# A hybrid decoder layer on one Trainium2 core: half of the mixer's output weights stay on chip for the last four tiles, and the row buffers that they take are given back late

## The chip, the cores and the metric

The kernel runs on one core of one Trainium2 chip. The metric is the device time of one execution in microseconds; lower is better. The time of before is the median of three runs, 3575.12 us.

## The reference

One decoder layer over 1024 tokens of width 1024. A projection feeds two token mixers, an RWKV-7 recurrence and a causal convolution; their outputs go through 512 x 1024 weights each, are gated and added. Then every token picks 128 experts (8 heads of 16) by product keys, and each expert is one row of a table `u` and one of a table `v`:

```python
h = h + (g_r * (y_rwkv @ rwkv_w_o) + g_c * (y_conv @ conv_w_o)) @ w_out
c = rms_norm(h)
idx, gates = top 16 of every head's key products of (c @ peer_w_q)
coef = gates * gelu(einsum('cd,ced->ce', c, u_tab[idx]))     # 128 rows of u for each token
h = h + einsum('ce,ced->cd', coef, v_tab[idx])               # and 128 rows of v
out = rms_norm(h + sigmoid(rms_norm(h) @ w_gate) * (p @ w_proj))
```

## The kernel before

All is float32. The tokens are eight tiles of 128 (NT = 8). The main loop has **turns** t = 0 to 9 of 128 **slots** s each. Every engine's program is written out slot by slot, in the same order on each, with semaphores between them; no engine reorders its own work. A slot number over the whole loop is g = 128 t + s.

In slot s of turn t these things stand next to each other:

- GpSimd issues one gather of 128 rows of `u` (L979, for dot s of tile t) and one of 128 rows of `v` (L987, for the token V_LAG = 140 slots back). A gather fills a buffer of 128 x 1024 float32, 512 KB (0.524 MB).
- VectorE takes the dot product of the `u` rows with the tile's tokens (`dot`, L2222), which frees that buffer.
- TensorE adds the `v` rows of one token, weighted by its coefficients (`add_tokens`, L1311), which frees that buffer.
- `front(t + 1, s)` does a piece of the next tile's mixers: the recurrence in slots 20 to 65, the **mixing** from slot MIX_AT = 66 on (the products with `w_c`, the convolution's output weights, and `w_r`, the recurrence's; the gates; then the product with `w_out` in slots 90 to 97), the queries and top-k after it.
- In turns 1 to 3, up to g = 445, TensorE also computes the projection of the last four tiles of tokens (`late_product`, L1399), whose inputs lie in the four buffers `e_late` and whose weights lie in `e_v`'s fifth one.

Which buffers the gathers use is decided by `gather_rows` from g alone, always the one free longest: U_FIRST is the four `e_u` buffers, V_FIRST four of `e_v`. From MORE_AT = 448 (turn 3, slot 64) U_LATER adds two of `e_late` (six in all) and V_LATER adds the fifth `e_v` and the other two of `e_late` (seven). LENT names two more buffers that `v` may use for part of a turn, in turns 1 to 3 alone: the gate buffer `e_gt` and the buffer `e_x` of the layer's input. In `row_free` GpSimd waits until the last user of the buffer is done; as it issues in order, whatever it waits for holds back all gathers behind.

SyncE issues all other transfers, in order. `front` on SyncE issues for each tile the gates, the input x, and at slot 66 and after it 16 transfers of 256 KB into a ring of 12 buffers: eight of `w_c`, then eight of `w_r` (`ring_load`), in part over the arena that the recurrence works in.

Of the kernel before, what the change touches and what calls it, by code (L numbers as in the profile page):

```python
# [169 lines left out]
def strip_of(lane, h):  # L170
# [4 lines left out]
ROWS = UW + VW + LW + 2  # L175
MORE_AT, PARK_AT = 3 * SLOTS + 64, SLOTS - 12
U_FIRST, V_FIRST = list(range(UW)), list(range(UW, UW + VW - 1))
U_LATER = U_FIRST + [UW + VW, UW + VW + 1]
V_LATER = V_FIRST + [UW + VW - 1, UW + VW + 2, UW + VW + 3]
# [6 lines left out]
                   (3, 2 * SLOTS + MIX_AT + 40, 3 * SLOTS + GATES_AT - 12)],  # L186
        X_ROW: [(1, SLOTS, SLOTS + X_AT - 12), (2, 2 * SLOTS + 26, 2 * SLOTS + X_AT - 12), (3, 3 * SLOTS + 26, MORE_AT)]}
# [8 lines left out]
def gather_rows():  # L196
# [13 lines left out]
    for g in range(NT * SLOTS + V_LAG):  # L210
        for i in LENT:
            for period, first, _ in LENT[i]:
                if g == first:
                    held[i] = ("lent", period)
        if g >= V_LAG:
            among = V_FIRST + lent_now(g, "v") if g < MORE_AT else V_LATER if g < NT * SLOTS else V_LATER + U_LATER
            take(g, among, "v", g - V_LAG, v_rows)
        if g == PARK_AT:
            parked_after = max(held[i][1] for i in LATE_ROWS) + 1
            for i in LATE_ROWS:  # L220
                held[i] = None
        if g < NT * SLOTS:
            take(g, U_FIRST + LATE_ROWS if g < PARK_AT else U_FIRST + lent_now(g, "u") if g < MORE_AT else U_LATER, "u", g, u_rows)
# [221 lines left out]
def trunk(nc, io, dram):  # L445

    with ExitStack() as ctx:
# [52 lines left out]
        rows_in = [u[i][:, :] for i in range(UW)] + [v[:, i, :] for i in range(VW)] + [late_x[:, i, :] for i in range(LW)] + [gt[:, :], xin]  # L500
        a_rstd = v[:, 0, :]
# [57 lines left out]
        s_w_q, s_w_tail = [sem(f"e_query_weights_in{i}") for i in range(len(W_Q_PARTS))], sem("e_tail_weights_in")  # L559
# [26 lines left out]
        s_w_out, s_keys = sem("e_out_weights_in"), sem("e_keys_in")  # L586
# [43 lines left out]
        def _(sp):  # L630
# [40 lines left out]
            def ring_load(n, which, m):  # L671
                k = which * KT + m
                if k >= RINGS:
                    sp.wait_ge(s_wu, 2 * KT * n + k - RINGS + 1)
                else:
                    sp.wait_ge(s_rp, REC_PE * 2 * (n + 1))
# [3 lines left out]
                sp.dma_start(ring[i][:, :, :], io[("w_c", "w_r")[which]][m]).then_inc(s_ring[i], 16)  # L680

# [55 lines left out]
            def front(n, s):  # L737
                lent = 2 <= n <= 4
                if s == (X_AT if lent else MIX_AT if n == 1 else 30 if n else 2):
                    x_load(n)  # L740
                if n and s == (GATES_AT if lent else 30):
                    gate_load(n, 0)
                for k in ring_loads_at(n, s):
                    ring_load(n, k // KT, k % KT)
# [112 lines left out]
            for t in range(NT + LAG + 1):  # L857
                for s in range(SLOTS):
# [24 lines left out]
                    if t == NT - 2 and s == SLOTS - 1:  # L883
                        sp.wait_ge(s_hps, 2 * NT)
                        sp.dma_start(w_ple[:, :, :], io["w_ple"]).then_inc(s_w_tail, 16)
                        sp.wait_ge(s_qps, 2 * NT)
                        sp.dma_start(w_proj, io["w_proj"]).then_inc(s_w_tail, 16)
                        sp.dma_start(g_fin, io["g_fin"].to_broadcast([P, D])).then_inc(s_w_tail, 16)
# [12 lines left out]
        def _(pool):  # L901
# [53 lines left out]
            def row_free(i, held, first):  # L955
                if held and held[0] == "lent" and i == GATE_ROW:
# [45 lines left out]
        def _(pe):  # L1002
# [254 lines left out]
            def tail_turned(m):  # L1257
# [1177 lines left out]
```

## Time and profile before

| what | value |
|---|---|
| median of three runs | 3575.12 us (3567.96 to 3577.49) |
| the profiled execution | 3571.64 us, its span 3569.9 us |
| TensorE, VectorE, GpSimd busy | 77%, 66%, 55% of the span |
| DMA packets | 1248.57 MB, mean 350 GB/s over the span |
| of these, the gathers (queue 0) | 1073.87 MB |
| mean granted TensorE clock | 0.858 of full speed |

Busy shares are means over stages that differ. A stretch of the loop can be cut out of the trace by its dots: there is one per slot, so slot 64 of turn 4 begins with the dot number 576. All stretches named below are cut at the starts of such dots. GpSimd's issue of a gather is a record of its own; a DMA share near or over 1 means that all 16 DMA engines had packets in work throughout.

### The profile page before, as it was taken

The page shows a single profiled execution, that of the slowest core. Times are in us where ns is not written, and L with a number is a line of the kernel's source. Part 1 is how long each engine was busy: PE and PEld are TensorE (multiplying, and loading weights), DVE is VectorE, ACT ScalarE, POOL GpSimd, SP SyncE. Part 2 cuts the span into 40 slices and gives each one's busy share as a digit, 9 for nine tenths or more (in the row PEclk, how much of TensorE's full clock was granted, in tenths as well). Part 3 has the DMA queues.
Part 4 walks back from the last instruction along what each step waited for, and adds up shares of the span by engine and source line. Part 5 has one row for each costly group of instructions (what it writes and reads, how often), then busy time and mean ns, then how long its engine had stood idle before and what let it go on. Part 6 is the DMA issues. An engine that isn't in the chain of part 4 may idle for free. (4 is left out here: it accounts for less than half of the span.)

```text
span 3569.9 us, 41989 instructions
## 1 busy us (share of the span) xinstructions
PE 2743.8 (77%) x15556; PEld 1277.8 (36%) x15556; DVE 2364.4 (66%) x6051; ACT 517.6 (14%) x1152; POOL 1971.4 (55%) x2093
## 2 busy tenths in 40 slices
PE   9898886888888789886756675667656777767787
PEld 7777762333323333333323331333313331212111
DVE  5678889676676667757676777777687747665100
ACT  3221311110111102011011101010111101111101
POOL 0014345555655566556665666656666666666663
PEclk9999997999999889997867886688767888888799
DMA  6558998999999999999999999999999999999995
GB/s 221 209 181 301 362 344 296 327 359 376 385 361 326 365 378 390 370 330 406 387 366 324 373 410 354 358 335 404 373 357 339 395 411 410 394 373 392 379 346 222
DMA packets 385725, 1248.57 MB, mean 350 GB/s; under 512 B 40560, under 2 KB 75120, under 8 KB 384752
## 3 DMA queue, kind: packets, MB, share of 16 engines
q0 software_dynamic: 294912, 1073.87, 79.5%
q1 hardware_dynamic: 90608, 172.01, 13.5%
q8 instruction: 123, 2.02, 0.2%
q14 instruction: 82, 0.67, 0.0%
HBM read 1217.80 MB, written 27.92 MB: 349 GB/s over the span
## 5 line engine op out<-in xcount | busy, mean ns | idle before, releaser
L2222 DVE CUSTOM_DVE_ANT_0 e_u<-e_u,e_c 128x1024 f32<-128x1024 f32 x776 | 941.0, 1213 | 322.5 <-DMA e_u<-in_u_tab,e_idx 237.8
L979 POOL DMA_INDIRECT e_u<-in_u_tab,e_idx x776 | 748.1, 964 | 717.6 <-DVE e_dots L2222 295.4
L1311 PE MATMUL e_acc<-e_v,e_wd 128*32 128x512 f32 x2844 | 835.2, 705 | 201.1 <-DMA e_v<-in_v_tab,e_idxT 130.7
L987 POOL DMA_INDIRECT e_v<-in_v_tab,e_idxT x711 | 676.0, 951 | 477.1 <-PE e_acc L1311 201.4
L1399 PE MATMUL e_pl<-e_late,e_v 128*128 128x512 f32 x608 | 338.3, 654 | 61.2 <-DVE e_side L2035 17.5
L2222 DVE CUSTOM_DVE_ANT_0 e_late<-e_late,e_c 128x1024 f32<-128x1024 f32 x248 | 300.3, 1212 | 119.8 <-DMA e_late<-in_u_tab,e_idx 85.6
L979 POOL DMA_INDIRECT e_late<-in_u_tab,e_idx x248 | 240.7, 970 | 168.9 <-DVE e_dots L2222 114.0
L1311 PEld LDWEIGHTS e_acc<-e_v,e_wd 128*32 128x32 f32 x2844 | 115.8, 117 | 577.2 <-issue 292.2
L1311 PE MATMUL e_acc<-e_late,e_wd 128*32 128x512 f32 x832 | 266.2, 737 | 66.2 <-DMA e_late<-in_v_tab,e_idxT 37.3
L1945 DVE SCALAR_TENSOR_TENSOR e_gbc<-e_hc,e_cw,e_gbc 128x128 f32<-128x128 f32 x960 | 303.4, 343 | 1.1 <-issue 0.7
L987 POOL DMA_INDIRECT e_late<-in_v_tab,e_idxT x208 | 198.0, 952 | 129.6 <-issue 59.9
L1014 PE MATMUL e_pd<-e_arena 64*64 64x64 f32 x3584 | 159.4, 241 | 124.8 <-ACT e_arena L1463 64.8
L1014 PEld LDWEIGHTS e_pd<-e_arena 64*64 64x64 f32 x3584 | 135.6, 151 | 243.8 <-ACT e_arena L1463 101.3
L1399 PEld LDWEIGHTS e_pl<-e_late,e_v 128*128 128x128 f32 x608 | 97.8, 193 | 310.2 <-issue 248.0
L1463 ACT ACTIVATE e_arena<-e_pd 128x512 f32<-128x512 f32 (+1 forms) x192 | 90.3, 470 | 751.7 <-remote 410.8
L1381 PE MATMUL e_acc<-e_v 128*128 128x256 f32 x608 | 150.8, 391 | 17.9 <-DMA e_v<-in_w_in 13.5
L1194 PE MATMUL e_pd<-e_w_out,e_actT 128*128 128x512 f32 x256 | 135.5, 660 | 23.5 <-DVE e_actT L2095 17.5
L1220 PEld LDWEIGHTS e_pd<-e_actT,e_w_q 128*128 128x128 f32 x1024 | 130.1, 206 | 51.1 <-issue 44.5
L1220 PE MATMUL e_pd<-e_actT,e_w_q 128*128 128x128 f32 x1024 | 140.2, 295 | 3.1 <-ACT e_actT L1511 3.1
L1274 PE MATMUL e_pd<-e_w_out,e_actT 128*128 128x512 f32 x256 | 127.1, 628 | 7.1 <-issue 4.9
L1381 PEld LDWEIGHTS e_acc<-e_v 128*128 128x128 f32 x608 | 113.2, 194 | 40.3 <-issue 15.0
L2231 DVE TENSOR_TENSOR e_x<-e_x,e_acc 64x512 f32<-64x512 f32 (+1 forms) x24 | 16.4, 683 | 154.3 <-PE e_acc L1311 131.0
(298 smaller groups left out, 3280.3 us busy)
## 6 DMA issues: line engine op xcount, KB each, us to landing
e_u<-in_w_in SPq DMA_DIRECT2D x38, 512.0 KB, 3.8
e_v<-in_w_in SPq DMA_DIRECT2D x38, 512.0 KB
e_v<-in_w_in SPq DMA_DIRECT2D x76, 256.0 KB
e_u<-in_u_tab,e_idx POOLq DMA_INDIRECT x776
e_zb<-in_w_c SPq DMA_DIRECT2D x48, 256.0 KB
e_v<-in_v_tab,e_idxT POOLq DMA_INDIRECT x711
e_arena<-in_w_r SPq DMA_DIRECT2D x32, 256.0 KB
e_zb<-in_w_r SPq DMA_DIRECT2D x32, 256.0 KB
```

What stands on the lines that cost most here:

```text
L979: pool.indirect_dma_start(out=rows_in[i], out_offset=None, in_=io["u_tab"], in_offset=bass.IndirectOffsetOnAxis(ap=idx[n % 2][:, j:j + 1], ...
L987: pool.indirect_dma_start(out=rows_in[i], out_offset=None, in_=io["v_tab"], in_offset=bass.IndirectOffsetOnAxis(ap=idxT[n % (LAG + 1)][:, ...
L1014: last = pe.matmul(pi[r, out, i * CH:(i + 1) * CH], a[r, i, :], b[r, i, :] if len(b.shape) == 3 else b[r, :], start=True, stop=True)
L1194: last = pe.matmul(pd[:, h * HALF:(h + 1) * HALF], mixt[:, k, :], w_out[:, k, h * HALF:(h + 1) * HALF], start=(k == 0), stop=(k == KT - 1))
L1220: last = pe.matmul(pd[:, h * P:(h + 1) * P], w_q[:, k, h * P:(h + 1) * P], actT[:, k, :], start=(k == 0), stop=(k == KT - 1))
L1274: last = pe.matmul(pd[:, h * HALF:(h + 1) * HALF], actT[:, k, :], w_ple[:, k, h * HALF:(h + 1) * HALF], start=(k == 0), stop=(k == KT - 1))
L1311: last = pe.matmul(acc[rows, cols], w[:, at_:at_ + 32], rows_in[row][:, cols], start=(step == 0), stop=True, skip_group_check=True)
L1381: last = pe.matmul(acc[:, first:first + BEHIND_T], w_b[i % BW][:, j, :], behind[:, j, :], start=(j == 0), stop=(j == KT - 1))
L1399: last = pe.matmul(pl[:, :], w_late[:, half, in_half, :], late[:, k, :], start=(k == 0), stop=(k == KT - 1))
L1463: act.activation(dst, src, ACT.Copy).then_inc(s_ra, 1)
L1945: dve.scalar_tensor_tensor(out=out, in0=hc[:, i, j:j + P], scalar=col(cw, j * CONV_TILES + i), in1=out, op0=ALU.mult, op1=ALU.add).then_in ...
L2222: dve.tensor_tensor_reduce(rows_in[i], rows_in[i], c[:, :], 1.0, 0.0, ALU.mult, ALU.add, dots[n % 2][:, j:j + 1]).then_inc(s_dot, 1)
```

## The change

The eight blocks of `w_c` are loaded once more for tile 4 (KEPT_FROM), into the four `e_late` buffers, and stay there till tile 7 is mixed; tiles 5 to 7 load no `w_c`. For tiles 4 to 7 the eight `w_r` loads go into eight ring buffers, all issued at slot 66. Until LAST_AT = 864 (turn 6, slot 96) `u` keeps its four buffers and `v` has the four and the fifth `e_v`, plus the lent ones, which are lent in every turn up to 6. From 864 on, buffers are as before. As the gate and x buffers are now lent in turns 4 to 6 too, the first gate load and the x load of tiles 5 to 7 stand at slots 66 and 84 in place of slot 30. The counts are these:

| g | u before | u now | v before | v now |
|---|---|---|---|---|
| below 448 | 4 | 4 | 4, with lent ones 4 to 6 | same |
| 448 to 863 | 6 | 4 | 7 | 5, with lent ones 5 to 7 (5 in slots 72 to 105, 6 from 54 to 71) |
| from 864 | 6 | 6 | 7 | 7 |

```diff
@@ -173,18 +173,21 @@
 
 
 ROWS = UW + VW + LW + 2
+KEPT_FROM, LAST_AT = 4, 6 * SLOTS + MIX_AT + 30
+KEPT_RING = (0, 1, 2, 3, 4, 5, 9, 10)
 MORE_AT, PARK_AT = 3 * SLOTS + 64, SLOTS - 12
 U_FIRST, V_FIRST = list(range(UW)), list(range(UW, UW + VW - 1))
+V_MORE = V_FIRST + [UW + VW - 1]
 U_LATER = U_FIRST + [UW + VW, UW + VW + 1]
-V_LATER = V_FIRST + [UW + VW - 1, UW + VW + 2, UW + VW + 3]
+V_LATER = V_MORE + [UW + VW + 2, UW + VW + 3]
 
 
 LATE_ROWS = list(range(UW + VW, UW + VW + LW))
 GATE_ROW, X_ROW = ROWS - 2, ROWS - 1
 GATES_AT, X_AT = MIX_AT, MIX_AT + 18
 LENT = {GATE_ROW: [(1, SLOTS, SLOTS + GATES_AT - 12), (2, SLOTS + MIX_AT + 40, 2 * SLOTS + GATES_AT - 12),
-                   (3, 2 * SLOTS + MIX_AT + 40, 3 * SLOTS + GATES_AT - 12)],
-        X_ROW: [(1, SLOTS, SLOTS + X_AT - 12), (2, 2 * SLOTS + 26, 2 * SLOTS + X_AT - 12), (3, 3 * SLOTS + 26, MORE_AT)]}
+                   *((t, (t - 1) * SLOTS + MIX_AT + 40, t * SLOTS + GATES_AT - 12) for t in range(3, NT - 1))],
+        X_ROW: [(1, SLOTS, SLOTS + X_AT - 12), *((t, t * SLOTS + 26, t * SLOTS + X_AT - 12) for t in range(2, NT - 1))]}
 LENT_TO = {GATE_ROW: "v", X_ROW: "v"}
 
 
@@ -208,19 +211,23 @@
                 last_use[i, period] = (kind, m)
 
     for g in range(NT * SLOTS + V_LAG):
+        if g == LAST_AT:
+            for i in LATE_ROWS:
+                held[i] = ("mixed", NT - 1)
         for i in LENT:
             for period, first, _ in LENT[i]:
                 if g == first:
                     held[i] = ("lent", period)
         if g >= V_LAG:
-            among = V_FIRST + lent_now(g, "v") if g < MORE_AT else V_LATER if g < NT * SLOTS else V_LATER + U_LATER
+            more = V_FIRST if g < MORE_AT else V_MORE
+            among = more + lent_now(g, "v") if g < LAST_AT else V_LATER if g < NT * SLOTS else V_LATER + U_LATER
             take(g, among, "v", g - V_LAG, v_rows)
         if g == PARK_AT:
             parked_after = max(held[i][1] for i in LATE_ROWS) + 1
             for i in LATE_ROWS:
                 held[i] = None
         if g < NT * SLOTS:
-            take(g, U_FIRST + LATE_ROWS if g < PARK_AT else U_FIRST + lent_now(g, "u") if g < MORE_AT else U_LATER, "u", g, u_rows)
+            take(g, U_FIRST + LATE_ROWS if g < PARK_AT else U_FIRST + lent_now(g, "u") if g < LAST_AT else U_LATER, "u", g, u_rows)
     return u_rows, v_rows, parked_after, last_use
@@ -413,12 +420,18 @@
 
 def ring_turn(n, k):
 
-    i = k % RINGS
-    return i, n * (2 if i < 2 * KT - RINGS else 1) + k // RINGS + 1
+    def uses(n):
+        return [j % RINGS for j in range(2 * KT)] if n < KEPT_FROM else list(KEPT_RING)
+
+    j = k if n < KEPT_FROM else k - KT
+    i = uses(n)[j]
+    return i, sum(uses(m).count(i) for m in range(n)) + uses(n)[:j + 1].count(i)
 
 
 def ring_loads_at(n, s):
 
+    if n >= KEPT_FROM:
+        return list(range(KT, 2 * KT)) if s == MIX_AT else []
+        kept = [late_x[:, m // 2, m % 2 * HALF:(m % 2 + 1) * HALF].rearrange("p (i t) -> p i t", i=PAIRS) for m in range(KT)]
             def ring_load(n, which, m):
                 k = which * KT + m
-                if k >= RINGS:
+                if k >= RINGS and n < KEPT_FROM:
                     sp.wait_ge(s_wu, 2 * KT * n + k - RINGS + 1)
                 else:
                     sp.wait_ge(s_rp, REC_PE * 2 * (n + 1))
@@ -678,6 +692,11 @@
                     sp.wait_ge(s_rv, REC_DVE * 2 * (n + 1))
                 i = ring_turn(n, k)[0]
                 sp.dma_start(ring[i][:, :, :], io[("w_c", "w_r")[which]][m]).then_inc(s_ring[i], 16)
+
+            def kept_load():
+                sp.wait_ge(s_lu, CHUNKS * COL_TILES)
+                for m in range(KT):
+                    sp.dma_start(kept[m][:, :, :], io["w_c"][m]).then_inc(s_w_out, 16)
 
             def x_load(n):
                 if n:
@@ -735,11 +754,13 @@
                 sp.dma_start(dram["out"][m], gt[:, :]).then_inc(s_outd, 16)
 
             def front(n, s):
-                lent = 2 <= n <= 4
+                lent = n >= 2
                 if s == (X_AT if lent else MIX_AT if n == 1 else 30 if n else 2):
                     x_load(n)
                 if n and s == (GATES_AT if lent else 30):
                     gate_load(n, 0)
+                if n == KEPT_FROM and s == MIX_AT:
+                    kept_load()
                 for k in ring_loads_at(n, s):
                     ring_load(n, k // KT, k % KT)
                 if n and s == MIX_AT + 13:
@@ -882,10 +903,10 @@
                         front(t + 1, s)
                     if t == NT - 2 and s == SLOTS - 1:
                         sp.wait_ge(s_hps, 2 * NT)
-                        sp.dma_start(w_ple[:, :, :], io["w_ple"]).then_inc(s_w_tail, 16)
+                        sp.dma_start(w_ple[:, :, :], io["w_ple"]).then_inc(s_w_out, 16)
                         sp.wait_ge(s_qps, 2 * NT)
-                        sp.dma_start(w_proj, io["w_proj"]).then_inc(s_w_tail, 16)
-                        sp.dma_start(g_fin, io["g_fin"].to_broadcast([P, D])).then_inc(s_w_tail, 16)
+                        sp.dma_start(w_proj, io["w_proj"]).then_inc(s_w_out, 16)
+                        sp.dma_start(g_fin, io["g_fin"].to_broadcast([P, D])).then_inc(s_w_out, 16)
             def row_free(i, held, first):
-                if held and held[0] == "lent" and i == GATE_ROW:
+                if held and held[0] == "mixed":
+                    pool.wait_ge(s_wu, (2 * held[1] + 1) * KT)
+                elif held and held[0] == "lent" and i == GATE_ROW:
             def mixer_product(n, which, m, x):
-                at_, turn = ring_turn(n, which * KT + m)
-                pe.wait_ge(s_ring[at_], 16 * turn)
+                if which == 0 and n >= KEPT_FROM:
+                    pe.wait_ge(s_w_out, 16 * (1 + KT))
+                    w = kept[m]
+                else:
+                    at_, turn = ring_turn(n, which * KT + m)
+                    pe.wait_ge(s_ring[at_], 16 * turn)
+                    w = ring[at_]
                 for i in range(PAIRS):
-                    last = pe.matmul(pd[:, m * P:(m + 1) * P], ring[at_][:, i, :], x[:, i, :],
+                    last = pe.matmul(pd[:, m * P:(m + 1) * P], w[:, i, :], x[:, i, :],
                                      start=(i == 0), stop=(i == PAIRS - 1))
                 last.then_inc(s_wu, 1)
                     pe.wait_ge(s_gp, m)
                 else:
                     pe.wait_ge(s_qT, 2 * NT)
-                    pe.wait_ge(s_w_tail, 16 * 3)
+                    pe.wait_ge(s_w_out, 16 * (1 + KT + 3))
                 turned(tail_h(m), s_ttr)
```

On **SyncE** the rows of tile 5's front, from the end of the turn before it on. Before:

```order
L712 DMA h_after_experts<-e_x 128x1024
L695 DMA e_x<-in_x 128x1024
L668 DMA e_gt<-mixer_gates 128x1024
L680 DMA e_zb<-in_w_c 128x512 x6
L680 DMA e_arena<-in_w_c 128x512 x2
L680 DMA e_arena<-in_w_r 128x512 x4
L654 DMA e_hc<-conv_input 128x4x158
L680 DMA e_zb<-in_w_r 128x512 x4
L668 DMA e_gt<-mixer_gates 128x1024
L649 DMA e_arena<-shifted_projection 128x1792
```

Now:

```order
L731 DMA h_after_experts<-e_x 128x1024
L682 DMA e_gt<-mixer_gates 128x1024
L694 DMA e_zb<-in_w_r 128x512 x6
L694 DMA e_arena<-in_w_r 128x512 x2
L668 DMA e_hc<-conv_input 128x4x158
L682 DMA e_gt<-mixer_gates 128x1024
L714 DMA e_x<-in_x 128x1024
L663 DMA e_arena<-shifted_projection 128x1792
```

The eight loads of `w_c` are gone, the `w_r` loads stand together, the first gate load stands right ahead of them, and the load of x has moved behind the second gate load. (`e_zb` and `e_arena` are where the ring lies.)

On **GpSimd** the gathers of slots 81 to 86 of turn 4. Before:

```order
L987 DMA e_v<-in_v_tab,e_idxT 128x1024
L979 DMA e_late<-in_u_tab,e_idx 128x1024
L987 DMA e_v<-in_v_tab,e_idxT 128x1024
L979 DMA e_u<-in_u_tab,e_idx 128x1024
L987 DMA e_v<-in_v_tab,e_idxT 128x1024
L979 DMA e_u<-in_u_tab,e_idx 128x1024
L987 DMA e_late<-in_v_tab,e_idxT 128x1024
L979 DMA e_u<-in_u_tab,e_idx 128x1024
L987 DMA e_late<-in_v_tab,e_idxT 128x1024
L979 DMA e_u<-in_u_tab,e_idx 128x1024
```

Now:

```order
L1010 DMA e_v<-in_v_tab,e_idxT 128x1024
L1002 DMA e_u<-in_u_tab,e_idx 128x1024
L1010 DMA e_v<-in_v_tab,e_idxT 128x1024
L1002 DMA e_u<-in_u_tab,e_idx 128x1024
L1010 DMA e_v<-in_v_tab,e_idxT 128x1024
```

The order of the gathers is the same; the buffers of `e_late` are gone from it, and the alternation of `e_v` and `e_u` goes on through the stretch.

## Rows read from the trace of the kernel before

Turns and slots are cut at the dots' starts, times are us from the span's start. A stretch A:B is followed by its length, then busy us and instruction count of each engine, the granted TensorE clock, the DMA share and the rate of the DMA.

**Rows 1.** The page: the span, and its DMA queues.

```profile
span 3569.9 us, 41989 instructions
...
q0 software_dynamic: 294912, 1073.87, 79.5%
q1 hardware_dynamic: 90608, 172.01, 13.5%
```

**Rows 2.** Busy time by stretch: slots 0-63 of turns 2 and 4.

```profile
core 0: us, PE busy (x) PEld busy (x) DVE busy (x) ACT busy (x) POOL busy (x), PEclk, DMA share, GB/s
968.00:1178.70 210.70, 182.56 (x1126) 66.42 (x1127) 155.96 (x410) 28.73 (x64) 118.93 (x125) 0.95 0.94 342
...
1800.10:1992.80 192.70, 120.98 (x971) 56.15 (x965) 151.83 (x404) 23.01 (x54) 117.96 (x123) 0.71 0.94 340
```

**Rows 3.** L2222 alone (two records a dot), slots 64-127, turn 4.

```profile
1992.80:2189.40 196.60, 78.33 (x129) 0.82 1.02 397
```

**Rows 4.** Slots 64-79, 80-111, 112-127 by stretch (columns above): turns 1 to 4.

```profile
812.90:913.50 100.60, 84.11 (x320) 34.40 (x321) 61.81 (x150) 6.21 (x19) 58.81 (x63) 0.88 0.99 381
...
1240.80:1340.10 99.30, 83.21 (x322) 33.62 (x323) 61.09 (x149) 7.15 (x19) 61.45 (x65) 0.90 0.98 381
1340.10:1392.60 52.50, 51.75 (x195) 19.79 (x195) 31.98 (x88) 5.33 (x8) 32.86 (x35) 1.00 1.03 395
...
1602.20:1655.60 53.40, 35.62 (x150) 17.48 (x152) 38.73 (x92) 9.61 (x17) 33.00 (x34) 0.68 1.03 403
...
1992.80:2046.60 53.80, 40.23 (x228) 18.43 (x224) 38.63 (x92) 10.18 (x22) 35.13 (x37) 0.86 1.02 386
2046.60:2134.70 88.10, 66.29 (x271) 27.96 (x273) 60.86 (x150) 5.28 (x17) 58.40 (x61) 0.85 1.03 410
2134.70:2189.40 54.70, 36.85 (x183) 15.19 (x184) 32.12 (x89) 5.80 (x9) 34.86 (x38) 0.75 1.00 387
```

**Rows 5.** DMA view, turn 4, slots 80-111: packets, MB, share.

```profile
q0 software_dynamic: 9214, 33.55, 95.4%
```

**Rows 6.** DMA view of turn 4, slots 64-79: packets, and issues.

```profile
DMA packets 7294, 20.79 MB, mean 386 GB/s; under 512 B 769, under 2 KB 1281, under 8 KB 7291
...
e_zb<-in_w_c SPq DMA_DIRECT2D x6, 256.0 KB
...
e_arena<-in_w_c SPq DMA_DIRECT2D x2, 256.0 KB
```

**Rows 7.** DMA view of turn 4, slots 0-63: issues of SyncE.

```profile
e_x<-in_x SPq DMA_DIRECT2D x1, 512.0 KB
e_gt<-mixer_gates SPq DMA_DIRECT2D x1, 512.0 KB
```

**Rows 8.** Waits in turn 4, slots 64-79: total us, times, longest.

```profile
DVE e_arena L1857 <- PE e_pd L1100: 9.5, 1, 9.5
```

**Rows 9.** Timeline of GpSimd, turn 4, slots 104-109.

```profile
2112.36 0.94 POOL L987 DMA_INDIRECT e_v<-in_v_tab,e_idxT  x1 [0.30 <-issue]
```

**Rows 10.** DMA view of turn 2, slots 80-111: rate in 40 slices of 2.48 us, packets.

```profile
GB/s 404 403 389 427 408 411 413 406 413 408 404 409 411 408 411 406 87 236 328 347 287 355 381 328 312 347 351 408 408 421 419 404 416 422 406 413 406 403 414 404
DMA packets 10939, 37.81 MB, mean 381 GB/s; under 512 B 1174, under 2 KB 1686, under 8 KB 10935
```

**Rows 11.** Timeline of turn 2 from 1268 us.

```profile
1281.67 0.94 POOL L987 DMA_INDIRECT e_v<-in_v_tab,e_idxT  x1 [5.97 <-PE e_acc L1311]
...
1282.91 0.94 POOL L979 DMA_INDIRECT e_u<-in_u_tab,e_idx  x1 [0.30 <-issue]
...
1288.37 1.22 DVE L2222 CUSTOM_DVE_ANT_0 e_u<-e_u,e_c 128x1024 f32<-128x1024 f32 x1 [4.24 <-DMA e_u<-in_u_tab,e_idx]
```

**Rows 12.** Waits in slots 80-111, turn 2.

```profile
POOL e_v L987 <- PE e_acc L1311: 14.7, 11, 6.0
```

**Rows 13.** The same of turn 4.

```profile
POOL e_late L987 <- PE e_acc L1311: 3.1, 3, 1.7
```

**Rows 14.** Waits in turn 2, slots 0-63.

```profile
DVE e_u L2222 <- DMA e_u<-in_u_tab,e_idx: 6.5, 7, 2.1
```

More of the change, by code:

```diff
@@ L558, in trunk @@
         s_const, s_iota = sem("e_constants"), sem("e_iota_then_spread_buffers_made")
-        s_w_q, s_w_tail = [sem(f"e_query_weights_in{i}") for i in range(len(W_Q_PARTS))], sem("e_tail_weights_in")
+        s_w_q = [sem(f"e_query_weights_in{i}") for i in range(len(W_Q_PARTS))]
         s_ident, s_vec, s_up, s_x = sem("e_identity_made"), sem("e_vectors_in"), sem("e_up_weights_in"), [sem(f"e_xT_pair_in{i}") for i in range(KT // 2)]
@@ L585, in trunk @@
         s_hps, s_h, s_hout = sem("e_h_in_psum"), sem("e_h_ready"), sem("e_h_out")
-        s_w_out, s_keys = sem("e_out_weights_in"), sem("e_keys_in")
+        s_w_out, s_keys = sem("e_out_weights_then_kept_conv_weights_then_tail_weights_in"), sem("e_keys_in")
         s_fv, s_var, s_rstd = sem("e_h_mean_square"), sem("e_h_variance"), sem("e_h_rstd")
```

## The prediction, made blind

> **What bounds the kernel now.** I read the page's queues first. The gathers are 1073.87 of 1248.57 MB, and their packets take 79.5% of sixteen engines' span, so the kernel lives on the rate at which rows of `u` and `v` arrive [rows 1]. The question is then in which slots the DMA is the limit, and I cut the loop at its dots and compared busy time by stretch.
>
> In slots 64 to 127 it is. Turn 4 needs 196.60 us there for 64 dots, with the DMA share over 1 [rows 3]. Of these, slots 80 to 111 need 88.10 us at 410 GB/s, which is 36.1 MB [rows 4]; queue 0 alone moves 33.55 MB, which is the 64 gathers of 32 slots at 0.524 MB each [rows 5]. So 410 GB/s is what a full DMA gives here, a gather costs 0.524 MB / 410 GB/s = 1.28 us, and a slot (two gathers and its share of the rest) 88.10 / 32 = 2.75 us. GpSimd could issue faster: 0.94 us and a gap of 0.30 us make 1.24 us a gather, 2.48 us a slot [rows 9]. Whatever the DMA's queue holds, it works off; time is lost only when the queue runs empty, and this happens only when GpSimd has no free row.
>
> In slots 0 to 63 it is not: 340 and 342 GB/s in turns 4 and 2, a share of 0.94 [rows 2]. There the recurrence's chain over TensorE, VectorE and GpSimd sets the pace. In slots 64 to 79 VectorE first waits 9.5 us for the last product of the recurrence [rows 8], while the DMA goes on through what is queued (share 1.02, rate 386) [rows 4].
>
> **The change, step by step.**
>
> *Bytes removed.* Tiles 5 to 7 drop eight loads of `w_c` of 256 KB (0.262 MB) each, six into the ring and two over the arena [rows 6]. That is 2.10 MB or 2.10 / 0.410 = 5.1 us a tile, 15.4 us in all, every bit of it in slots 64 to 79 of turns 4 to 6. Tile 4 saves nothing: eight of its loads only go to `e_late` and not to the ring.
>
> The Trainium skill (DMA: Bandwidth & Descriptors, section on where 436 GB/s comes from) puts the limit for reads from HBM near 358 GB/s, by which these bytes would be worth 17.6 us, not 15.4; the 410 GB/s in this trace is above that limit, so the measured rate decides.
>
> *Loads moved.* The first gate load and the x load of tiles 5 to 7 stand in slots 0 to 63 before [rows 7], where the DMA has room (0.94). They move to slots 66 and 84, at 0.524 MB or 1.28 us each, where it has none. The x load puts +1.28 us into slots 80 to 111 of three turns: **+3.8 us**. The gate load is counted in the next step.
>
> *Slots 64 to 79.* During VectorE's 9.5 us GpSimd can fill only the free `u` rows: six before, four now. So two rows of `u`, and two of `v` which alternate with them, four gathers or 5.1 us of DMA work, aren't done under that wait. In turns 4 to 6 I get 20.79 − 2.10 + 0.52 = 19.21 MB [rows 6], 46.9 us at 410 GB/s, plus 5.1 us of empty queue: 52.0 us against 53.80 [rows 4]. The rate there has never been 410 on the mean but 386, so the gain of 1.8 us isn't to be trusted: I take **0** (−2 to +4 us a turn). Bytes removed and rows taken away thus cancel each other. In turn 3 there is no byte to gain: 50.8 us for its 20.8 MB (that of turn 4) plus 5.1 make 55.9 against 53.40 [rows 4]: **+2.5 us**.
>
> *Slots 80 to 111.* Here `v` has seven rows before and five now, as X and gate buffers are given back. The nearest rows are turns 1 and 2, where `v` has four. Their stretches took 100.60 and 99.30 us at 381 GB/s [rows 4]; turn 2's 37.81 MB [rows 10] would take 92.2 us at 410, so 7.1 us was an empty queue, and turn 1 gives the same (38.3 MB, 93.5 us). With seven rows nothing is lost. The rate by slices shows where the 7 us go: it is over 400 up to slice 16, then 87, 236, 328, and it comes back ten slices later [rows 10]. The timeline has the cause: GpSimd waits 5.97 us for a `v` row that TensorE still has to add, because TensorE is itself held by the mixing; it issues `v` at 1281.67 and `u` at 1282.91, and VectorE has waited 4.24 us for these rows when its dot starts at 1288.37 [rows 11]. In all GpSimd waits 14.7 us in eleven places for rows of `v` in turn 2 [rows 12], 3.1 us in turn 4 [rows 13]. A fifth row lets GpSimd go one slot further before it stands: two gathers, 2.6 us of queue. 7.0 − 2.6 = 4.4 us a tile, four tiles (turns 3 to 6): **+17.6 us**. Bounds are 0 (five rows are enough; TensorE has 66.29 us of work there in turn 4, 83.21 in turn 2 [rows 4], so it may catch up sooner) and 28 us (the fifth row brings nothing).
>
> *Slots 112 to 127.* Turn 2, with few rows, took 52.50 us, turn 4 with many 54.70 [rows 4]: **0**.
>
> *Slots 0 to 63.* The same rate with four rows and with seven [rows 2]. VectorE waits there on rows of `u` for 6.5 us in turn 2 [rows 14], partly beside other waits: **0**, upper bound 6.5 × 3 = 19.5 us.
>
> *Waits.* The new waits of TensorE for the kept weights are met long before. The move of `w_r` to one burst at slot 66 is read from slot 82 or later and its 2.1 MB are in turn 4's count already: 0. GpSimd's wait for the last mixing before it takes `e_late` again, at slot 96 of turn 6, stands after the products with `w_c`: 0.
>
> **Sum.** 2.5 + 0 + 17.6 + 3.8 = +23.9 us. The profiled execution took 3571.64 us, 3.5 us below the median of the three runs and inside their range; 3571.64 + 23.9 = **3595 us**, forecast A. Its own range is 3583 to 3612, mostly from the 0 to 28 us of slots 80 to 111.
>
> **Rivals.** A difference of 0.3%, 10.7 us, is about the least that a measurement of this kernel can tell from none.
>
> B, *nothing to be seen*: five rows of `v` carry the DMA over most of the mixing, since TensorE is no longer loaded with the late projection, and the cost left (some 4 to 10 us, and 3.8 for x) is met by bytes that do count in part. 3565 to 3585, taken at 3575. For it speaks 66.29 against 83.21 us of TensorE's work [rows 4]; against it, that the 5.97 us wait hangs on TensorE waiting and not on its load.
>
> C, *faster*: buffers don't matter, and bytes do. A row is in use only from its issue to its dot. In an emptied queue this took 1288.37 − 1282.91 = 5.46 us [rows 11], and four rows at 2.75 us a slot cover 11.0 us. If the queue only holds surplus work, all 15.4 us of bytes come out: 3571.6 − 15.4 = 3556 us. It decides if slots 64 to 79 shrink by 4 us or more in turns 4 to 6 while 80 to 111 stay under 89 us. Against it: [rows 10], where four rows did let the rate fall.
>
> The Trainium skill (DMA: Bandwidth & Descriptors, section Anatomy of one DMA, the part on GpSimd's path) speaks for C: a fixed 2.0 us plus the bytes at 436 GB/s, which makes 3.2 us a gather as an estimate. The trace's 5.46 us, of which 0.94 is the issue, is above that.
>
> D, *much slower*: the buffers are missed everywhere. 28 us in slots 80 to 111, 19.5 in 0 to 63, 3.8 for x, and 5.1 a turn in 64 to 79 of turns 4 to 6 with no bytes gained from them (15): +66, 3637 us. For it: every slot that starves holds the recurrence's chain as well, as all share VectorE and GpSimd. Against it: turn 2's slots 0 to 63 at the rate of turn 4's [rows 2].
>
> **How the numbers follow.** A 0.47, B 0.22, C 0.18, D 0.13. Slower by over 0.3% is A and D less a part of A's lower edge: 0.58. Within 0.3% is B and that part, less some of B's edge: 0.23. Faster 0.19 (C, B's lower edge). The range that leaves out D and the lower part of C is 3553 to 3616 us.
>
> **What would show it.** In the trace after: total packets near 1242.3 MB. Slots 64 to 79 of turns 4 to 6 within 2 us of before (C: 49 us or less). Slots 80 to 111 of turns 3 to 6 near 93 us (A), 89 (B, C), 96 (D), with a dip of the rate near slot 90 and GpSimd waiting on TensorE's adds for about 10 us a turn rather than 3. Slots 0 to 63 at 190 to 194 us in turns 4 to 6 (D: 196 or more). I am wrong if the rate in slots 80 to 111 stays over 405 with five rows, or if slots 0 to 63 turn out to live on the spare rows.

## The result: 1.74% slower, and the profile after

| kernel | runs | median, us | range, us |
|---|---|---|---|
| before | 8 | 3575.02 | 3559.64 to 3577.49 |
| changed | 8 | 3634.19 | 3625.46 to 3637.64 |

The ratio is 1.0174 (95% interval 1.0156 to 1.0191), some +62 us (59 us between the medians), where I had forecast +24 us, and at most 3616 us. The page of the changed kernel's profile, against [rows 1]:

```profile
span 3641.7 us, 41968 instructions
...
DMA packets 382269, 1242.27 MB, mean 341 GB/s; under 512 B 40176, under 2 KB 74736, under 8 KB 381296
...
q0 software_dynamic: 294912, 1073.87, 78.5%
q1 hardware_dynamic: 87152, 165.71, 12.9%
```

The traffic is what it should be: 172.01 − 165.71 = 6.30 MB of queue 1 are gone, the total is the forecast 1242.3 MB. The span is 72 us longer. This execution is 9 us above the median, and 14 of the 72 us lie ahead of slot 64 of turn 3, where nothing is changed; so below I compare the stretch from there to the end of turn 6. It took 1366.8 us before and 1426.0 now, +59.2 us.

Busy time by stretch (columns as in [rows 2]): slots 0 to 63 of turn 2; slots 80 to 111 of turn 3; slots 0 to 63, 64 to 79, 80 to 111 and 112 to 127 of turn 4; slots 0 to 63 of turn 5.

```profile
core 0: us, PE busy (x) PEld busy (x) DVE busy (x) ACT busy (x) POOL busy (x), PEclk, DMA share, GB/s
974.70:1184.90 210.20, 183.55 (x1127) 67.32 (x1127) 155.91 (x410) 28.77 (x64) 119.00 (x125) 0.94 0.94 343
1672.30:1767.00 94.70, 74.74 (x306) 31.25 (x299) 61.16 (x150) 5.29 (x17) 60.63 (x64) 0.86 1.00 382
1817.70:2022.80 205.10, 123.65 (x967) 55.16 (x963) 152.29 (x404) 22.86 (x53) 118.94 (x124) 0.72 0.88 320
2022.80:2079.30 56.50, 43.73 (x228) 20.04 (x228) 38.80 (x91) 10.17 (x22) 32.05 (x34) 0.77 0.96 355
2079.30:2174.00 94.70, 74.00 (x285) 30.09 (x278) 61.07 (x150) 5.29 (x17) 60.57 (x64) 0.80 0.99 380
2174.00:2219.90 45.90, 34.09 (x161) 13.81 (x161) 32.03 (x88) 4.63 (x7) 29.68 (x32) 0.77 0.97 367
2219.90:2431.60 211.70, 124.70 (x971) 55.57 (x973) 152.82 (x405) 24.18 (x56) 122.27 (x128) 0.69 0.89 322
```

Turn 2 is as before (210.20 against 210.70 in [rows 2]). Slots 80 to 111 of turn 4 took 94.70 us where [rows 4] have 88.10, and slots 64 to 79 took 56.50 for 53.80. The last stretch of the turn is shorter, 45.90 for 54.70 [rows 4]. But the following slots 0 to 63 make it up and more: 205.10 in turn 4 for 192.70 [rows 2], and 211.70 in turn 5 for 191.8. In turn 4 their rate fell from 340 to 320 GB/s, their DMA share from 0.94 to 0.88.

Summed over the turns, and with the experiments beside it (all worked out in the same way from the starts of the dots; us more than before, one profile each; where nothing was changed in them, the 1362 us ahead of this stretch came out between 6 us shorter and 11 us longer, and the two kernels below that differ from before only in turns 1 to 3, `early_u` and `early_split`, give −5 us in the last column and −5.3 and −6.7 us in the one ahead of it; so 5 us in a cell mean nothing):

| kernel | slots 64-79, turns 3-6 | 80-111, turns 3-6 | 112-127 of turns 3-5 with the next turn's 0-63 | the whole, slot 64 of turn 3 to end of turn 6 |
|---|---|---|---|---|
| before | 214.1 | 364.2 | 738.2 | 1366.8 |
| changed | +9.3 | +19.3 | +30.2 | +59.2 |
| forecast | +2.5 | +21.4 | 0 | +23.9 |
| changed, `w_c` loaded as before | +10.2 | +19.4 | +23.1 | +52.4 |
| before with `u` at four | +29.7 | +2.4 | +24.1 | +56.2 |
| the same in slots 0-65 alone | +8.2 | −1.4 | +34.6 | +40.0 |
| before with `v` at five | +5.9 | +12.1 | −12.2 | +6.4 |
| before without `w_c` loads of tiles 5-7 | −7.7 | +4.2 | −4.5 | −8.0 |
| changed, lent buffers to `u` | −7.2 | +17.8 | −8.9 | −0.7 |
| changed, lent and fifth `e_v` to `u` | −11.0 | +40.1 | −4.8 | +24.1 |
| before, lent ones to `u` in turns 4-6 as well | −4.5 | +3.7 | −11.3 | −12.2 |

(The whole also holds slots 112 to 127 of turn 6, at most 3 us either way.) Slots 0 to 63 of turns 4 to 6 alone took 51.6 us more, and slots 112 to 127 of turns 3 to 5, just ahead of them, 21.5 us less. So one step failed outright: slots 0 to 63, forecast at 0 with a bound of 19.5 us, by 30 us even with what the stretch ahead of them gave.

### The profile page after: what moved, and what is told of

It reads as the page before. It is cut to its first block, busy times and chain, and to the rows that moved or that the text cites. A ratio compares the mean times of both kernels' runs of the same rounds, so it can differ in the third digit from the quotient of the medians.

```text
span 3641.7 us, 41968 instructions
## 1 busy us (share of the span) xinstructions
PE 2778.0 (76%) x15556; PEld 1285.5 (35%) x15556; DVE 2369.1 (65%) x6051; ACT 519.5 (14%) x1152; POOL 1971.1 (54%) x2093
## 3 DMA queue, kind: packets, MB, share of 16 engines
q1 hardware_dynamic: 87152, 165.71, 12.9%
## 4 chain that ended last, share of the span: by engine, by line
PE 37%; DMA 14%; DVE 14%; issue 13%; another core or an unknown queue 12%; POOL 6%; ACT 2%; SPq 1%; POOLq 0%; ACTq 0%; DVEq 0%
PE e_acc L1339 10%; DMA e_u<-in_u_tab,e_idx 6%; DVE e_u L2250 6%; DMA e_v<-in_v_tab,e_idxT 5%; PE e_pl L1427 5%; PE e_pd L1222 3%; PE e_pd L1037 3%; PE e_acc L1384 3%; PE e_pd L1248 3%; POOL e_v L1010 2%; PE e_acc L1409 2%; POOL e_u L1002 2%; PE e_pd L1147 2%; PE e_ps L1272 1%
## 5 line engine op out<-in xcount | busy, mean ns | idle before, releaser
L2250 DVE CUSTOM_DVE_ANT_0 e_u<-e_u,e_c 128x1024 f32<-128x1024 f32 x914 | 1109.2, 1214 | 439.3 <-DMA e_u<-in_u_tab,e_idx 337.6
L1002 POOL DMA_INDIRECT e_u<-in_u_tab,e_idx x914 | 878.6, 961 | 875.9 <-DVE e_dots L2250 428.5
L1339 PE MATMUL e_acc<-e_v,e_wd 128*32 128x512 f32 x3084 | 905.6, 713 | 242.8 <-DMA e_v<-in_v_tab,e_idxT 172.4
L1010 POOL DMA_INDIRECT e_v<-in_v_tab,e_idxT x771 | 736.8, 956 | 520.3 <-PE e_acc L1339 209.1
L1427 PE MATMUL e_pl<-e_late,e_v 128*128 128x512 f32 x608 | 339.5, 656 | 54.7 <-DVE e_side L2063 15.5
L1002 POOL DMA_INDIRECT e_late<-in_u_tab,e_idx x110 | 107.0, 972 | 104.0 <-DVE e_dots L2250 86.9
L2250 DVE CUSTOM_DVE_ANT_0 e_late<-e_late,e_c 128x1024 f32<-128x1024 f32 x110 | 132.9, 1212 | 41.0 <-DMA e_late<-in_u_tab,e_idx 28.9
L1339 PE MATMUL e_acc<-e_late,e_wd 128*32 128x512 f32 x360 | 124.4, 670 | 27.1 <-DMA e_late<-in_v_tab,e_idxT 21.6
L1272 PE MATMUL e_ps<-e_keys,e_qT 64*128 64x128 f32 x256 | 76.8, 387 | 69.5 <-remote 57.3
```

What stands on the lines that cost most here:

```text
L1002: pool.indirect_dma_start(out=rows_in[i], out_offset=None, in_=io["u_tab"], in_offset=bass.IndirectOffsetOnAxis(ap=idx[n % 2][:, j:j + 1], ...
L1010: pool.indirect_dma_start(out=rows_in[i], out_offset=None, in_=io["v_tab"], in_offset=bass.IndirectOffsetOnAxis(ap=idxT[n % (LAG + 1)][:, ...
L1272: pe.matmul(score_px[:, p, :], qT[r, h, :], keys[r, h, :], start=True, stop=True).then_inc(s_sc, 1)
L1339: last = pe.matmul(acc[rows, cols], w[:, at_:at_ + 32], rows_in[row][:, cols], start=(step == 0), stop=True, skip_group_check=True)
L1427: last = pe.matmul(pl[:, :], w_late[:, half, in_half, :], late[:, k, :], start=(k == 0), stop=(k == KT - 1))
L2250: dve.tensor_tensor_reduce(rows_in[i], rows_in[i], c[:, :], 1.0, 0.0, ALU.mult, ALU.add, dots[n % 2][:, j:j + 1]).then_inc(s_dot, 1)
```

## The experiments

Each was compared with runs of the kernel before on the same chip, whose median was 3568.5 to 3571.4 us in these sets; the ratio is to those, with its 95% interval.

Theory U: it is the four buffers of `u`, in the slots of the recurrence. Rivals: the buffers of `v`, the mere number of buffers, the moved loads, and for the bytes, that they are worth something or nothing.

### What the bytes give back

`rows_only`, an edit of the changed kernel: every tile loads `w_c` again, the `e_late` buffers stand empty.

```diff
-KEPT_FROM, LAST_AT = 4, 6 * SLOTS + MIX_AT + 30
+KEPT_FROM, LAST_AT = NT, 6 * SLOTS + MIX_AT + 30
-                    pe.wait_ge(s_w_out, 16 * (1 + KT + 3))
+                    pe.wait_ge(s_w_out, 16 * (1 + 3))
```

> The changed kernel's buffers and load places with the traffic of before: tiles 4 to 7 load their eight blocks of w_c into the ring again, the e_late buffers stand empty. Theory R (the lost buffers made the kernel slower, the 6.29 MB gave something back): slower than the changed kernel by up to 15 us, so +60 to +75 us against before. Theory R0 (the bytes were hidden, the DMA has idle time anyway with few buffers): +60 us as the changed kernel, within 5 us. Theory L (the moved loads or the kept weights did the harm): under +40 us.

Measured: 3630.48 us, 1.0174 (1.0153 to 1.0195), the ratio of the changed kernel. Theory R0 stands: with few buffers 6.29 MB of traffic, 15.4 us at 410 GB/s, cost nothing that can be measured, though the two intervals together leave about 10 us either way.

`bytes_only`: the kernel before, where these loads are left out of tiles 5 to 7 and their `w_r` loads stand together at slot 66, as in the changed one. `w_out`'s buffer is read in place of the missing weights, so it doesn't compute the layer.

```diff
+KEPT_FROM = 5
...
     if n >= KEPT_FROM:
         return list(range(KT, 2 * KT)) if s == MIX_AT else []
...
+                if which == 0 and n >= KEPT_FROM:
+                    w = w_out[:, 0:PAIRS, m * P:(m + 1) * P]
```

> The kernel before with all its buffers and load places, but tiles 5 to 7 load no w_c at all (their product reads w_out's buffer in its place, so the convolution's half of these tiles is not the layer's), and their w_r loads go out together at slot 66. What the removed bytes are worth by themselves: 15.4 us faster if slots 64 to 79 follow the bytes at 410 GB/s as my forecast had it, 0 to -5 us if the DMA's backlog only moves to another stretch.

Measured: 3569.4 us, 1.0005 (0.9991 to 1.0019): nothing either, and here 15.4 us are excluded. Slots 64 to 79 of turn 5 before:

```profile
2381.20:2437.20 56.00, 39.96 (x229) 18.69 (x228) 38.80 (x93) 10.16 (x22) 35.68 (x38) 0.89 1.01 380
```

and of turns 4 and 5 of `bytes_only`:

```profile
1989.80:2041.40 51.60, 40.76 (x232) 19.46 (x228) 38.30 (x92) 10.16 (x22) 33.26 (x35) 0.84 1.01 380
2375.90:2426.70 50.80, 39.80 (x233) 19.27 (x232) 38.42 (x93) 10.16 (x22) 33.27 (x35) 0.88 1.01 379
```

They are shorter, 51.60 us for 53.80 [rows 4] and 50.80 for 56.00, at rates of 380 GB/s for 386 and 379 for 380. Over the turns this stretch gives back 7.7 us in this profile, half of the 15.4 that I had priced, and the whole execution nothing. Where it goes isn't shown: the other cells of this row of the table are within 5 us.

### Whose buffers

`u_four` and `v_five`, each one line in the kernel before (and `LAST_AT` defined as in the changed one):

```diff
-... U_FIRST + lent_now(g, "u") if g < MORE_AT else U_LATER, "u", g, u_rows)
+... U_FIRST + lent_now(g, "u") if g < LAST_AT else U_LATER, "u", g, u_rows)
```

```diff
-... if g < MORE_AT else V_LATER if g < NT * SLOTS else ...
+... if g < MORE_AT else V_LATER[:5] if g < LAST_AT else V_LATER if g < NT * SLOTS else ...
```

> The kernel before, but u keeps four buffers until slot 96 of turn 6; v has its seven, nothing else changes, two e_late buffers stand empty. Theory U (it is the u buffers: in slots 0 to 63 VectorE's dots are held up by the recurrence, GpSimd stands for the u buffer and both streams stop): +40 to +55 us, of it +12 to +20 us in slots 0 to 63 of each of turns 4 to 6. Theory V (it is the v buffers): within 10 us of before.

> The kernel before, but v has five buffers until slot 96 of turn 6; u has its six. Theory V: +40 us or more. Theory U: +5 to +15 us, in slots 80 to 111 of turns 3 to 6 where TensorE is late with the adds, and slots 0 to 63 as before.

Measured: `u_four` 3629.87 us, 1.0174 (1.0150 to 1.0198); `v_five` 3585.35 us, 1.0050 (1.0032 to 1.0068). Two buffers of `u` fewer cost as much as the whole change; two of `v` fewer cost 18 us. The two don't add up to the change, 62 + 18 against 62 us: `u_four` alone loses 29.7 us in slots 64 to 79, the changed kernel 9.3, and why isn't shown. GpSimd's waits in slots 0 to 63 of turn 4 (total, times, longest), with `u` at four:

```profile
POOL e_u L980 <- DVE e_dots L2223: 39.1, 19, 5.2
```

and with `v` at five:

```profile
POOL e_v L988 <- PE e_acc L1312: 30.3, 15, 6.1
...
POOL e_u L980 <- DVE e_dots L2223: 0.9, 3, 0.3
```

GpSimd stands for 30 to 39 us on one of the two streams in both. But the waits for dots and for adds have to be taken together, since one can take the place of the other. Before, the same stretch has 12.2 us for dots and these for adds:

```profile
POOL e_late L987 <- PE e_acc L1311: 10.0, 6, 2.8
...
POOL e_v L987 <- PE e_acc L1311: 4.4, 3, 2.2
```

That is 26.6 us in all. With `v` at five it is 31.2: the wait for adds took over from the wait for dots. With `u` at four it is 42. The stretch took 198.0 and 202.8 us for 192.7, the gathers' rate in it 336 GB/s (66.53 MB) and 320 (64.85 MB). In the table `v`'s loss lies in slots 80 to 111 (+12.1), where I had put it, and the stretches behind it don't add to it. (This profile's whole, +6.4, is below the 18 us of the runs.)

`u_four_rec` has four buffers of `u` only while `g % SLOTS < MIX_AT`:

> The kernel before, but u has four buffers only in slots 0 to 65 of turns 4 to 6 and six in slots 66 to 127; v has seven. Theory R (it is the recurrence, whose waits hold up VectorE's dots, that makes u's buffers count): most of the 61 us of the run with four everywhere, +30 to +60 us. Theory E (it is the waits at the turn's end and at slot 64, when VectorE stands for 8 to 15 us and the DMA fills what is free): under +20 us.

Measured: 3620.41 us, 1.0130 (1.0110 to 1.0151), +46 us: three quarters of the loss comes with four buffers in slots 0 to 65 alone; the recurrence runs in slots 20 to 65. Of GpSimd's 39.8 us for dots in slots 0 to 63 of the changed kernel's turn 4, 10.4 lie in slots 0 to 19, ahead of the recurrence, and 29.4 in its slots. Slots 0 to 63 and 64 to 79 of its turn 4, and GpSimd's wait in the first:

```profile
1796.10:2013.10 217.00, 122.96 (x959) 54.97 (x959) 152.90 (x404) 23.37 (x54) 122.80 (x128) 0.68 0.87 318
2013.10:2069.40 56.30, 43.25 (x234) 20.43 (x234) 38.65 (x91) 10.55 (x23) 35.88 (x37) 0.78 1.01 378
```

```profile
POOL e_u L980 <- DVE e_dots L2223: 44.7, 18, 6.4
```

217.00 us for 192.70, and from slot 66 on, with six buffers again, 56.30 us.

### Who gets the lent buffers

`lent_to_u`, one line of the changed kernel:

```diff
-    return [i for i in LENT if LENT_TO[i] == kind and any(...)]
+    return [i for i in LENT if (LENT_TO[i] if g < MORE_AT else "u") == kind and any(...)]
```

> The changed kernel with one edit: from slot 64 of turn 3 on the lent gate and x buffers go to u, not to v, so u has 5 (slots 106 to 25), 6 (26 to 53), 5 (54 to 71) and 4 (72 to 105) and v five throughout. Theory U (u's buffers rule slots 0 to 63, which the run with four of u showed at +61 us and the one with five of v at +16 us): +25 to +40 us against before, the wait of GpSimd for dots in slots 0 to 63 falls from some 37 us a turn to under 15. Theory N (only the number of buffers counts, whoever has them): still +60 us.

Measured: 3579.67 us, 1.0025 (1.0012 to 1.0038), some +9 us. With the same number of buffers, the kept weights and the same loads, six sevenths of the loss are gone; theory N falls, and the gain is larger than I expected of U. GpSimd's wait for dots in slots 0 to 63 of turn 4 is 0.9 us, for 39.8. Slots 0 to 63 and 80 to 111 of its turn 4:

```profile
1801.90:1996.90 195.00, 119.72 (x975) 54.62 (x977) 153.19 (x405) 23.82 (x57) 123.18 (x128) 0.72 0.95 351
2049.40:2143.00 93.60, 73.56 (x312) 31.52 (x313) 60.96 (x150) 5.28 (x17) 60.02 (x64) 0.87 0.99 381
```

195.00 us for 205.10; slots 80 to 111, where `u` has four and `v` five, stay at 93.60.

`kept_u` goes on: the fifth `e_v` buffer to `u` too, so `v` has four.

> The changed kernel with the kept weights; from slot 64 of turn 3 to slot 95 of turn 6 v has only its first four buffers, and u gets the fifth of e_v and the two lent ones: u 6 (slots 106 to 25), 7 (26 to 53), 6 (54 to 71), 5 (72 to 105). Theory U1 (u needs five or six everywhere, v does with little): not slower than the run with the lent ones to u, at +0 to +9 us. Theory B (a balance: the fifth buffer of v is worth more in slots 80 to 111, where GpSimd waits for TensorE's adds, than the sixth of u): +15 to +30 us.

Measured: 3598.50 us, 1.0069 (1.0048 to 1.0091): theory B of this run's text. Slots 80 to 111 went from +17.8 to +40.1 us, (40.1 − 17.8) / 4 = 5.6 us a turn for the buffer that went from `v` to `u`, while the other stretches hardly moved.

`more_u`, `u_seven` and `u_eight` ask whether `u` wants more than six. `more_u` is the kernel before with the edit of `lent_to_u`, `U_LATER + lent_now(g, "u")`, and the changed kernel's places for the gate and x loads; the others only share the thirteen buffers anew (`U_LATER` with three or four of `e_late`).

> The kernel before with its buffers and all its loads of w_c, but the gate and x buffers are lent to u in turns 4 to 6 as well (u has 6 to 8, v seven), and so the first gate load and the x load of tiles 5 to 7 stand at slots 66 and 84. Theory U carried upwards (each buffer of u still brings something in slots 0 to 63): -5 to -15 us. Theory S (six are enough, and the two moved loads fall into the stretch where the DMA is full): +4 to +8 us.

> The kernel before with the same thirteen buffers shared out anew from slot 64 of turn 3: all four of e_late to u (eight), v five. Theory S (six of u are enough): +16 us, as with v at five and u at six. Theory U carried upwards: under +8 us, and under the run with five of v by 8 us or more.

> The same with three of e_late to u (seven) and one to v (six). Theory S: +5 to +8 us. Theory U carried upwards: 0 to -8 us.

Measured: `more_u` 3570.21 us, 0.9991 (0.9975 to 1.0007); `u_eight` 3593.18 us, 1.0062 (1.0050 to 1.0074); `u_seven` 3575.63 us, 1.0017 (1.0001 to 1.0032). Beyond six, buffers of `u` bring nothing measurable, as with `u` at eight the kernel is no better than with `v` at five and `u` at six. In `more_u` the moved x load is what is new in slots 80 to 105: slots 80 to 111 took 3.7 us more, in one profile.

### Turns 1 to 3, where both streams have four

`early_u`, one line of the kernel before:

```diff
-LENT_TO = {GATE_ROW: "v", X_ROW: "v"}
+LENT_TO = {GATE_ROW: "u", X_ROW: "u"}
```

`early_split` lends only the gate buffer to `u`.

> The kernel before with one edit: in turns 1 to 3, where u and v have four buffers each, the lent gate and x buffers go to u in place of v. Theory U (slots 0 to 63 of turns 1 to 3 are slow, 210 us against 191 in turns 4 to 6, because GpSimd waits there 35 us a turn for dots with four buffers of u): -15 to -35 us, slots 0 to 63 of turn 2 at 200 us or less. Theory P (those slots are slow because TensorE has the late projection to do as well, 183 us busy against 121): within 6 us, and v, down to four, may make it slower.

> The kernel before, in turns 1 to 3 the gate buffer lent to u and the x buffer to v. Theory U: about half to all of the gain of the run with both to u, -8 to -25 us. Theory P: within 6 us.

Measured: `early_u` 3537.68 us, 0.9902 (0.9880 to 0.9925); `early_split` 3543.74 us, 0.9927 (0.9904 to 0.9949). Theory U again, in turns that the change doesn't touch: slots 0 to 63 of turns 1 to 3 are 25.3 us shorter together. Turn 2 of `early_u`, and its waits of GpSimd:

```profile
958.50:1161.60 203.10, 184.74 (x1150) 67.98 (x1150) 157.26 (x410) 29.37 (x66) 119.63 (x126) 0.97 0.97 359
```

```profile
POOL e_v L987 <- PE e_acc L1311: 44.1, 29, 4.7
...
POOL e_u L979 <- DVE e_dots L2222: 1.2, 4, 0.3
```

TensorE has as much work as in [rows 2] (184.74 us against 182.56). GpSimd's wait for adds grew to 44.1 us, but that for dots all but went, where before it had 35.5 us for dots and 18.6 for adds; together 54.1 us became some 47, and the stretch takes 203.10 us, not 210.70.

Last, the lent buffers to `u` in all turns: `more_early` on the kernel before, `kept_early` on the changed one, and `bytes_more`, which is `more_early` with the `w_c` loads of tiles 5 to 7 left out, as in `bytes_only` ("the run before the last" in its text is `more_early`).

> The kernel before, gate and x buffers lent to u in every turn from 1 to 6 (so their loads for tiles 5 to 7 stand at slots 66 and 84). Theory U: the gain of lending them to u in turns 1 to 3 (31 us) stays, and turns 4 to 6, where u has six anyway, give -5 to +3 us: -28 to -36 us.

> The changed kernel, gate and x buffers lent to u in every turn from 1 to 6: -31 us of turns 1 to 3 and +9 us as in the run that lent them to u from slot 64 of turn 3 on, so -18 to -26 us against before. Slower than the run without the kept weights by 5 to 12 us: what the four buffers of e_late are worth as rows is more than what 6.29 MB less are worth. If the two come out within 3 us, the bytes do pay for the buffers once u has five or six.

> The run before the last (lent to u in every turn), without any load of w_c for tiles 5 to 7 (that product reads w_out's buffer instead, so these tiles' convolution half is not the layer's). What the bytes are worth when no stream lacks buffers. Theory D (the queue is never empty in slots 64 to 127 then, so each byte counts): 10 to 15 us faster than that run. Theory H (the bytes are hidden whatever the buffers): within 4 us of it, as without the lent buffers, where it was 0.05% (-0.09 to 0.19).

Measured: `more_early` 3531.60 us, 0.9885 (0.9866 to 0.9904), the fastest kernel that computes the whole layer and faster than both that I started with; `kept_early` 3538.45 us, 0.9914 (0.9893 to 0.9935); `bytes_more` 3526.55 us, 0.9869 (0.9846 to 0.9892). The kept weights come out 7 us slower by the medians, 10 by the ratios, even with the lent buffers in `u`'s hands, but the two intervals overlap, so this isn't shown. The bytes come out at 5 us by the medians (0.9869 against 0.9885, intervals overlap too): theory D isn't shown, nor H excluded.

## Why the prediction was wrong, step by step

*Slots 0 to 63, the step that failed.* I wrote "The same rate with four rows and with seven" and took 0 from it, with an upper bound of 19.5 us; it was +30.2 us, slots 112 to 127 ahead of them included, and 51.6 us without. The evidence was there and I read the wrong rows, twice. First, [rows 2] give a rate of all queues, 342 against 340 GB/s. The queues of these two stretches in the kernel before (packets, MB, share), turn 2:

```profile
q0 software_dynamic: 17850, 65.01, 84.3%
q1 hardware_dynamic: 4458, 6.97, 9.9%
```

and turn 4:

```profile
q0 software_dynamic: 17521, 63.82, 91.1%
q1 hardware_dynamic: 432, 1.57, 2.2%
```

Turn 2 carries 6.97 MB of the late projection. Its gathers ran at 65.01 MB / 210.7 us = 309 GB/s, those of turn 4 at 63.82 / 192.7 = 331: not the same rate at all. As both stretches hold 64 slots of gathers, this is little else than their lengths. The changed kernel's turn 4 gives 64.49 / 205.1 = 314:

```profile
q0 software_dynamic: 17709, 64.49, 86.6%
```

And I had the lengths in front of me, 210.70 and 192.70 us, and passed over the difference; `early_u` shows with the same work on TensorE that 7.6 of the 18 us are buffers. What makes the other 10, the late projection's work or its bytes or buffers still missing, isn't shown. Second, for `u` I looked at VectorE's waits, 6.5 us [rows 14]. Here the shortage shows at the engine that wants a buffer. GpSimd's waits for dots and for adds in the same stretch of turn 2 before:

```profile
POOL e_u L979 <- DVE e_dots L2222: 35.5, 19, 4.0
...
POOL e_v L987 <- PE e_acc L1311: 15.8, 8, 4.2
```

in turn 4 before, with six buffers, for dots:

```profile
POOL e_u L979 <- DVE e_dots L2222: 7.4, 7, 2.1
POOL e_late L979 <- DVE e_dots L2222: 4.8, 4, 2.4
```

and in turn 4 of the changed kernel:

```profile
POOL e_u L1002 <- DVE e_dots L2250: 39.8, 20, 5.9
```

For dots that is 35.5 us with four buffers, 12.2 with six, 39.8 with four again (in turns 5 and 6: 18.0 and 21.3 before, 37.4 and 35.7 in the changed kernel). What it looks like in the timeline of the changed kernel, turn 5 (from 2309 us on):

```profile
2309.37 0.94 POOL L1002 DMA_INDIRECT e_u<-in_u_tab,e_idx  x1 [0.30 <-issue]
...
2313.69 0.94 POOL L1002 DMA_INDIRECT e_u<-in_u_tab,e_idx  x1 [0.30 <-issue]
...
2319.38 0.42 DVE L1876 TENSOR_TENSOR e_arena<-e_pd,e_arena 128x256 f32<-128x256 f32 x1 [9.20 <-PE e_pd L1037]
...
2320.24 1.21 DVE L2250 CUSTOM_DVE_ANT_0 e_u<-e_u,e_c 128x1024 f32<-128x1024 f32 x1
...
2321.74 0.94 POOL L1002 DMA_INDIRECT e_u<-in_u_tab,e_idx  x1 [5.87 <-DVE e_dots L2250]
```

At 2313.69 GpSimd issues into the last free buffer of `u`. VectorE stands 9.20 us for a product of the recurrence, and its next dot, queued behind that, comes at 2320.24; so GpSimd stands 5.87 us, and no `v` row is issued behind it either. The rate by slices of 0.75 us from 2300 to 2330 us:

```profile
GB/s 273 186 235 300 339 306 257 224 295 355 382 388 431 415 421 421 404 415 415 328 366 333 317 311 317 279 109 11 0 0 0 98 300 333 246 371 344 350 300 289
```

From slice 27 to 30, 2320.2 to 2323.2 us, the DMA moves next to nothing. Two buffers more would cover two slots more of such a stop, by an estimate 6.4 us at 205.10 / 64 = 3.2 us a slot. With `u` at four (turn 4 of `u_four`) GpSimd's wait for dots grew by 27 us and that for adds shrank by 12; with `v` at five the wait for adds grew by 16 and that for dots shrank by 11. Why the first grows so much more isn't shown. GpSimd's order may be part of it, and that a late `v` row holds up TensorE, which computes the recurrence too: I didn't try either alone.

*The bytes* were priced at 5.1 us a tile in slots 64 to 79 and are worth about nothing: 1.0174 with and without them. The step took each byte there for time because the DMA's share was 1.02 [rows 4]. In `bytes_only` this stretch did get 7.7 us shorter, and the execution did not; the prediction has no step that asks whether time won in one stretch is lost in another.

*Slots 64 to 79*: forecast +2.5 us for turn 3 and 0 (−2 to +4 each) for the others; measured +2.9 for turn 3, and +2.7, +0.7, +2.9. The sizes were near, in part by luck; that bytes and buffers cancel was not the reason, as `rows_only`, with the bytes back, gives +10.2 in place of +9.3.

*Slots 80 to 111*: forecast 17.6 + 3.8 = +21.4 us, measured +19.3. `v_five` alone gives +12.1, `more_u` with the moved x load +3.7, `u_four` +2.4, which add up to 18.2; so most of it is `v`'s buffers, as forecast. The terms inside were off: I gave the fifth buffer 2.6 us a turn; `kept_u` against `lent_to_u` shows 5.6. The sign that I named, GpSimd waiting some 10 us a turn for adds, is there in `v_five` (14.2 us in turn 4, for 4.4 before with both lines of `v`), but in the changed kernel's turn 4 it waits 6.4 us for adds and 8.5 for dots (0.6 before). So that the sum came out so near is in part luck. The dip of the rate that I expected near slot 90 is there, in the changed kernel's turn 4 (40 slices of 2.37 us), as in [rows 10] but shallower:

```profile
GB/s 296 279 368 423 416 416 412 405 405 410 412 410 408 408 408 412 410 260 273 284 334 332 344 386 362 343 365 382 318 410 415 419 403 410 412 412 410 401 408 414
```

*Slots 112 to 127*: forecast 0, but they are 8.8 us shorter in turn 4, with 16.8 MB in place of 21.2 (367 GB/s × 45.9 us, 387 × 54.7); the rest is fetched in the next turn. The number of buffers isn't the reason: this stretch took 43.8 us in `early_split`, which has the same thirteen there as before. So it can only be judged together with the slots 0 to 63 behind it.

*Of the rivals*, the size is D's (+66 forecast), to which I had given 0.13, and its upper bound of 19.5 us for slots 0 to 63 was still too low. Its sentence "every slot that starves holds the recurrence's chain as well" fits the timeline above, but no run tests it. Its split (28 us in slots 80 to 111, 19.5 in 0 to 63, 15 in 64 to 79, 3.8 for x) isn't the measured one (19.3 with x, 30.2, 9.3), so its total was near by luck. C is excluded by `u_four`, where buffers alone cost 62 us, and by `bytes_only`. The Trainium skill's figures for the transfers (DMA: Bandwidth & Descriptors), which I weighed there, decided nothing: the strip above holds slices of 408 to 423 GB/s, above the 358 GB/s of its section on where 436 GB/s comes from, and whether the time of one gather matters here was not tried.

## What to carry to other kernels

Before you price buffers that a change takes away, read how long the engine that fills them waits for a free one, stage by stage and over all its streams, since one wait can take the place of another, and compare the rate of that stream's own queue, not of all queues. Two streams that share an issuer don't need buffers alike: the stream whose consumer is held up by another chain (here VectorE's dots behind the recurrence) lost 1.74% with four in place of six, the other 0.50% with five in place of seven, and giving the first the two spare ones was worth 1% for one changed line. A busy share of the DMA near one is no reason to price removed bytes as time: leaving out 6.29 MB was worth nothing that could be measured, with few buffers or with many.

## What was not expected of the hardware

Nothing that the runs single out. A DMA share of 1.00 to 1.02 went with rates from 370 to 410 GB/s, so a share near one did not show that fewer bytes would save time: `bytes_only` kept a share of 1.01 in slots 64 to 79 with 2.10 of the 20.79 MB no longer asked for there, and took as long as before on the whole.
